# Hybrid decoder trunk: the first sixteen adaLN weight tiles loaded outside the weight ring, from two queues

## The diff under test

Sixteen tiles of a new buffer `first` lie in the memory that the FFN's `hidH` and others use later. SyncE loads the even tiles into it, with the first FFN unit after tile 10; ScalarE's queue loads the odd ones, between the prompt and the parameter loads. Four semaphores count four tiles each. The ring then holds no tile of these blocks, so six FFN units come into it at once. The splits of the first three units come later in the order of ScalarE and VectorE. Some semaphores are merged, and the transposes of one helper are done in another order.

```diff
 def load_order():
     groups = {unit_at(l, stage, place) + LOOK: n for (l, stage, place), n in ADA_FIRST.items()}
-    out = [("a", n) for n in range(4)] + [("m", n) for n in range(LOOK)] + [("a", n) for n in range(4, 16)]
+    out = []
     for n in range(NL * UNITS):
-        if n >= LOOK:
-            out.append(("m", n))
+        out.append(("m", n))
...
+            first = sb("first", [P, FIRST, UC], c=c0)
+        first_in = [sem(f"first_in{i}") for i in range(FIRST // 4)]
...
# SyncE
+                if n < FIRST:
+                    sp.dma_start(first[:, n], src).then_inc(first_in[n // 4], 16)
+                else:
+                    load(sp, "a", n, raw[:, raw_of("a", n)], src)
...
-            for kind, n in LOADS:
+            for n in range(0, 12, 2):
+                ada_load(n)
+            in_load(0, 0, 0)
+            for n in range(12, FIRST, 2):
+                ada_load(n)
+            for kind, n in LOADS[1:]:
...
# TensorE, ada_units
-                    has_landed(pe, "a", n)
-                    src = raw[:, raw_of("a", n), :].rearrange("p (b j i) -> p j b i", j=4, i=32)
+                    if n < FIRST:
+                        pe.wait_ge(first_in[n // 4], 64)
+                        tile = first[:, n, :]
+                    else:
+                        has_landed(pe, "a", n)
+                        tile = raw[:, raw_of("a", n), :]
+                    src = tile.rearrange("p (b j i) -> p j b i", j=4, i=32)
...
# ScalarE, after the two loads of the prompt and before the parameter loads
+            for n in range(1, FIRST, 2):
+                l, k = ADA_BLOCKS[n // 8]
+                kt = n % 8
+                act.dma_start(first[:, n], w_ada[l, kt * P:(kt + 1) * P, k * D:(k + 1) * D]).then_inc(first_in[n // 4], 16)
...
+            root(0, 0)
+            root_copy(0, 0)
             for k in range(LOOK):
                 split_hi(act, k)
-            root(0, 0)
-            root_copy(0, 0)
             apply_norm(0, 0)
...
# VectorE
-            for k in range(LOOK):
-                split_lo(dve, k)
             inverse_root(0, 0)
             normed_samples(0, 0)
             for p_ in range(4):
                 normed(0, 0, p_)
-            for b in range(2):
-                to_mod(b)
+            split_lo(dve, 0)
+            to_mod(0)
+            to_mod(1)
             wait(dve, "mod_ready", 0, 1)
             gains(0, 0)
             scale_samples(0, 0)
-            for p_ in range(4):
+            split_lo(dve, 1)
+            low(0, 0, 0)
+            split_lo(dve, 2)
+            for p_ in range(1, 4):
                 low(0, 0, p_)
```

More of the change, by code:

```diff
@@ L31 @@
 WARM = 10
+FIRST = 16
 UW = NT + 10
@@ L373, in trunk @@
                 ("u_s", 3 * KT), ("u_hi", 3 * KT), ("u_lo", 3 * KT), ("shift_hi", 3), ("te_s", HY // 2), ("sil_done", HY // 2), ("hid_f", HY // 2),
-                ("fb", 8), ("fb_s", 8), ("conv_base", 4), ("uf", KT),
+                ("fb", 8), ("fb_s", 8), ("conv_base", 4),
                 ("root_q", 3), ("rec_q", 3), ("spread_q", 3),
@@ L399, in trunk @@
         set_mask = sem("set_mask")
[L400 to L403, removed]
+        alpha_in = sem("alpha_in")
         dve_seq = sem("dve_seq")
@@ L552, in ada_load @@
                 kt = n % 8
-                load(sp, "a", n, raw[:, raw_of("a", n)], w_ada[l, kt * P:(kt + 1) * P, k * D:(k + 1) * D])
+                src = w_ada[l, kt * P:(kt + 1) * P, k * D:(k + 1) * D]
+                if n < FIRST:
+                    sp.dma_start(first[:, n], src).then_inc(first_in[n // 4], 16)
+                else:
+                    load(sp, "a", n, raw[:, raw_of("a", n)], src)
             def in_load(L, f, k):
@@ L733, in final_T @@
             def final_T(k):
-                wait(pe, "uf", 0, k)
+                pe.wait_ge(fin_act, k + 1)
                 for t in range(2):
@@ L745, in ca_sums @@
             def ca_sums(L):
-                pe.wait_ge(wca_in, (L + 1) * 16)
+                pe.wait_ge(alpha_in, (L + 1) * 80)
                 for j in range(4):
@@ L756, in alpha @@
                 wait(pe, "ca_done", L)
-                pe.wait_ge(wal_in, (L + 1) * 64)
-                pe.wait_ge(set_zero, 1)
+                pe.wait_ge(set_pool, 4)
                 for jj in range(2):
@@ L815, in sample_T @@
                         rows_ = slice(0, P) if br == "A" else slice(64 * (g // 2), 64 * (g // 2) + 64)
[L816 to L821, removed]
+                        k_ = K[br][rows_, 2 * p_ + g // 2 if br == "A" else p_, NT - 32:NT]
+                        mm(AUX[bank][32 * g:32 * g + 32, p_ * w:p_ * w + kw], k_, ident[rows_, rows_], start=True, stop=True)
+                for p_ in range(2):
+                    for g in range(4):
+                        last = mm(AUX[bank][32 * g:32 * g + 32, p_ * w + kw:(p_ + 1) * w], V[br][:, 2 * p_ + g // 2, NT - 32:NT],
+                                  ident[:, :], start=True, stop=True)
                 last.then_inc(S[br + "_sT"], 1)
@@ L1060, in _ @@
             group_done(pe, NL - 1, "out1", KT - 1)
-            pe.wait_ge(fin_act, 1)
+            pe.wait_ge(fin_act, KT + 1)
             for t in range(2):
@@ L1084, in _ @@
             g.memset(qs[:, :, :], 0.0)
-            g.memset(wal[:, :], 0.0).then_inc(set_zero, 1)
+            g.memset(wal[:, :], 0.0).then_inc(set_pool, 1)
             n_mask = [1]
@@ L1141, in mixer @@
                 else:
-                    pool.wait_ge(set_zero, 1)
-                g.dma_start(wca[:, :, :], w_in[L, :, C_CA:C_CA + 32].rearrange("(k p) n -> p k n", p=P)).then_inc(wca_in, 16)
+                    pool.wait_ge(set_pool, 4)
+                g.dma_start(wca[:, :, :], w_in[L, :, C_CA:C_CA + 32].rearrange("(k p) n -> p k n", p=P)).then_inc(alpha_in, 16)
                 for j in range(4):
-                    g.dma_start(wal[32 * j:32 * j + 16, :], gla_w_alpha[lx].rearrange("o r n -> (o r) n")).then_inc(wal_in, 16)
+                    g.dma_start(wal[32 * j:32 * j + 16, :], gla_w_alpha[lx].rearrange("o r n -> (o r) n")).then_inc(alpha_in, 16)
                 wait(pool, "x_ready", L, 2 * KT - 1)
@@ L1337, in final_scaled @@
                 c = PC["fnorm"] + k
-                a(uf[:, k], x[:, k], ACT.Copy, scale=par_all[:, 0, c:c + 1]).then_inc(S["uf"], 1)
+                a(uf[:, k], x[:, k], ACT.Copy, scale=par_all[:, 0, c:c + 1]).then_inc(fin_act, 1)
             def mixer(L):
@@ L1553, in _ @@
                 a(stage[:, t, 0:512], bank[:, :], ACT.Copy, scale=rc[:, t:t + 1]).then_inc(fin_act, 1)
-                act.wait_ge(fin_act, 2 + t)
+                act.wait_ge(fin_act, KT + 2 + t)
                 act.dma_start(y_p[0, t * P:(t + 1) * P, 0:512], stage[:, t, 0:512]).then_inc(y_out, 16)
@@ L1569, in _, with V_, own @@
             dve.sem_inc(lo_done, SLOTS)
-            n0 = [0]
+            seq = [0]
+            def V_(ins):
+                ins.then_inc(dve_seq, 1)
+                seq[0] += 1
+            def own(L):
+                dve.wait_ge(dve_seq, seq[0])
             def st_(ins):
-                ins.then_inc(dve_set, 1)
-                n0[0] += 1
-                dve.wait_ge(dve_set, n0[0])
+                V_(ins)
+                own(0)
             dve.wait_ge(set_pe, 1)
@@ L1630, in _ @@
             dve.sem_inc(set_mask, 1)
[L1632 to L1640, removed]
             def to_mod(b):
@@ L2050, in mixer @@
                         evacuated(dve, L, "q", 3)
-                        dve.wait_ge(set_zero, 1)
+                        dve.wait_ge(set_pool, 4)
                         v.tensor_copy(qs[:, 0:4, 0:NB], Q["A"][:, :, T:NT]).then_inc(S["A_qs"], 1)
```

## The program it belongs to

```python
for l in range(DEPTH):
    mod = (c @ w_ada[l] + b_ada[l]).reshape(B, N_SUB, 3, D_MODEL)[:, :, :, None, :]
    h = ada_norm(x, norm_gain[l, 0], mod[:, 0, 0], mod[:, 0, 1])
    x = x + 0.5 * mod[:, 0, 2] * swiglu(h, w_ffn_in[l, 0], w_ffn_out[l, 0])
    h = ada_norm(x, norm_gain[l, 1], mod[:, 1, 0], mod[:, 1, 1])
    y, ... = mixer_block(h, ...)
    x = x + mod[:, 1, 2] * y
    h = ada_norm(x, norm_gain[l, 2], mod[:, 2, 0], mod[:, 2, 1])
    x = x + 0.5 * mod[:, 2, 2] * swiglu(h, w_ffn_in[l, 1], w_ffn_out[l, 1])
# ada_norm(x, g, shift, scale) = rmsnorm(x, g) * (1 + scale) + shift
```

## Baseline

| | |
|---|---|
| median of 3 runs | 1533.81 us (1533.71 to 1533.85) |
| profiled execution, its own time | 1533.24 us |
| its span | 1531.3 us |
| mean granted TensorE clock | 0.996 |
| TensorE busy | 1498.2 us (98%) |
| VectorE busy | 931.0 us (61%) |
| ScalarE busy | 786.1 us (51%) |
| DMA | 317.27 MB, mean 207 GB/s |
| first slice of 40: TensorE busy, in tenths | 4 |

### Profiler output for the unedited kernel

How to read it: one execution, slowest core, us unless ns; L and a number is a source line. 1 busy time by engine, 2 the same in 40 slices (tenths; PEclk the granted TensorE clock), 3 DMA queues, 4 the chain that set the end, 5 groups by cost and what they waited for, 6 DMA issues and landing times.

```text
span 1531.3 us, 31276 instructions
## 1 busy us (share of the span) xinstructions
PE 1498.2 (98%) x13094; PEld 1405.4 (92%) x13094; DVE 931.0 (61%) x1632; ACT 786.1 (51%) x1268; POOL 63.7 (4%) x95
## 2 busy tenths in 40 slices
PE   4999999999999999999999999999999999999998
PEld 2899999998998999999999999999988898999997
DVE  3455546786865677455466545577776667755543
ACT  2444434775536566445355444467644555744443
POOL 3000000000010010000000000000001000000000
PEclk9999999999999999999999999999999999999999
DMA  7778887597586665898957879777768666578561
GB/s 247 218 229 247 248 243 218 165 256 222 148 228 184 195 179 144 231 262 238 255 174 212 240 224 277 215 194 209 216 170 217 180 192 204 147 225 231 166 185 53
DMA packets 457726, 317.27 MB, mean 207 GB/s; under 512 B 10580, under 2 KB 434940, under 8 KB 457587
## 3 DMA queue, kind: packets, MB, share of 16 engines
q1 hardware_dynamic: 451952, 299.44, 68.8%
q0 software_dynamic: 4576, 14.05, 3.3%
q10 hardware_dynamic: 1058, 1.79, 0.3%
HBM read 307.00 MB, written 8.31 MB: 206 GB/s over the span
## 4 chain that ended last, share of the span: by engine, by line
PE 95%; DVE 2%; DMA 2%; issue 0%; ACT 0%; ACTq 0%; DVEq 0%
PE bank L502 29%; PE bank L503 27%; PE bank L504 27%; PE bank L643 4%; PE bank L799 3%; DMA raw<-in_w_ada 1%; PE bank L878 1%; PE bank L655 1%; DMA stage<-in_x_prompt 1%; DVE wlo L467 1%; PE bank L855 0%; PE bank L836 0%; PE bank L892 0%; PE bank L821 0%; PE bank L913 0%
## 5 line engine op out<-in xcount | busy, mean ns | idle before, releaser
L467 DVE TENSOR_TENSOR wlo<-raw,whi 128x1024 fp32r<-128x1024 f32 (+1 forms) x436 | 517.5, 1199 | 404.0 <-ACT whi L459 403.6
L502 PE MATMUL bank<-hH,whi 128*128 128x264 f32 x2048 | 590.3, 288 | 1.1 <-DVE hL L1562 1.0
L503 PE MATMUL bank<-hL,whi 128*128 128x264 f32 x2048 | 580.7, 284 | 0.0
L504 PE MATMUL bank<-hH,wlo 128*128 128x264 f32 x2048 | 580.0, 283 | 0.0
L459 ACT ACTIVATE whi<-raw 128x1024 fp32r<-128x1024 f32 (+1 forms) x436 | 443.7, 1034 | 200.1 <-PE bank L504 169.6
L502 PEld LDWEIGHTS bank<-hH,whi 128*128 128x128 f32 x2048 | 385.7, 188 | 26.5 <-issue 21.0
L503 PEld LDWEIGHTS bank<-hL,whi 128*128 128x128 f32 x2048 | 386.1, 189 | 0.0
L504 PEld LDWEIGHTS bank<-hH,wlo 128*128 128x128 f32 x2048 | 384.2, 188 | 0.0
L502 PE MATMUL bank<-hidH,whi 128*128 128x264 f32 x704 | 203.6, 289 | 0.0
L503 PE MATMUL bank<-hidL,whi 128*128 128x264 f32 x704 | 199.9, 284 | 0.0
L504 PE MATMUL bank<-hidH,wlo 128*128 128x264 f32 x704 | 199.9, 284 | 0.0
(11 more groups left out here) (311 smaller groups left out, 1717.2 us busy)
## 6 DMA issues: line engine op xcount, KB each, us to landing
raw<-in_w_ffn_in SPq DMA_DIRECT2D x176, 512.0 KB, 5.4
raw<-in_w_ada SPq DMA_DIRECT2D x144, 512.0 KB, 4.3
raw<-in_w_in SPq DMA_DIRECT2D x120, 512.0 KB, 4.6
raw<-in_w_ffn_out SPq DMA_DIRECT2D x64, 512.0 KB, 6.3
raw<-in_w_ffn_out SPq DMA_DIRECT2D x32, 384.0 KB, 6.4
raw<-in_w_out SPq DMA_DIRECT2D x16, 512.0 KB, 5.0
out<-st POOLq DMA_DIRECT2D x12, 512.0 KB, 4.3
st<-in_state_hgrn POOLq DMA_DIRECT2D x8, 512.0 KB, 5.8
```

The costliest lines, as they stand in the source:

```text
L467: nc.vector.tensor_tensor(wlo[:, s, 0:w], raw[:, r, 0:w], whi[:, s, 0:w].bitcast(F), ALU.subtract).then_inc(lo_done, 1)
L502: nc.tensor.matmul(out, a, rh, start=start, stop=False)
L503: nc.tensor.matmul(out, a, rl, start=False, stop=False)
L504: return nc.tensor.matmul(out, b, rh, start=False, stop=stop)
```

## On the chip

The kernel needs nearly the same time, 0.43% less.

| | before | after |
|---|---|---|
| median | 1533.85 us (5 runs) | 1526.93 us (5 runs, 1526.34 to 1528.15) |
| ratio after / before | | 0.9957, 95% interval 0.9942 to 0.9971 |
| profiled execution: time, span | 1533.24, 1531.3 us | 1528.15, 1526.3 us |
| mean granted TensorE clock | 0.996 | 0.992 |
| TensorE busy | 1498.2 us | 1486.5 us |

A forecast was written before the change was run, and what follows sets the result against it. The prediction took the prologue before as bound by the six-slot ring; after, parameters at 28.4 us plus 21.4 us put the first FFN matmul near 49.8 instead of 50.75 us, giving 1532.9 us, range 1528.5 to 1537.0.

The forecast's parts named there:

- the other edits, merged semaphores and the reordered transposes: Edits of the change besides the new tile loading; the prediction took their effect as nothing.
- A gain of 0.95 us: In the prologue, the first FFN matmul was to start near 49.8 us instead of 50.75 us.
- The 24 small parameter loads, queued behind the odd tiles, hold TensorE up.: In the prologue, TensorE waits for parameter loads queued behind two stage loads and eight tiles on ScalarE's queue, 5.3 MB.
- They land at 28.4 us.: Parameter loads in the prologue: 10.6 MB move first on two equal queues, 26 us at about 410 GB/s.
- The way to slower: ScalarE's queue gets a third of the bandwidth; parameters land near 33 us, matmul starts near 54.5, time 1537.5 us.
- From there 21.4 us to the first FFN matmul.: Serial prologue path after the parameters land: transposes, tiles 4 to 11, norm steps, one split and a last 5.2 us.
- faster tiles: adaLN tiles in the prologue at 0.64 us, as seen for some, would give 2 us more.
- the squares: Term of the serial prologue path between tiles 4 to 7 and tiles 8 to 11, put at 2.0 us.
- the spread of the root: Term of the serial prologue path after tiles 8 to 11, put at 2.0 us.
- the normalising multiplies: Term of the serial prologue path after the rstd copy and before the one split, put at 2.6 us.
- VectorE's setup of the parameters: Chain of about 6.5 us in the prologue, said to run beside TensorE's and not end last.
- Only a shift of that matmul moves the end.: From the first FFN matmul, at 50.75 us before, TensorE is nearly always busy, so only shifting it changes the time.

## Afterwards

### Why the prediction was wrong

The whole change took the kernel from 1533.85 to 1526.93 us; 1532.9 us was forecast, with a range from 1528.5 to 1537.0 us.

**The main cause, and the step that failed.** The prediction took "the other edits, merged semaphores and the reordered transposes" as nothing. The reordered transposes are the whole gain. Put alone into the kernel before they gave 1525.52 us against 1533.38 us on the same chip, a ratio of 0.9950 (0.9936 to 0.9963). In branch C of each mixer, sixteen matmul calls transpose the last columns of K and V. K's use 64 rows of TensorE's array and V's 128, and they alternated: the block took 4.49 us. Eight of K and then eight of V take 0.93 us. Two layers give 7.1 us. What costs is the change of rows, not the alternation of K and V: with K and V alternating as before but K transposed over 128 rows too, the block took 0.84 us and the kernel 1526.05 us. The old order changes between 64 and 128 rows 15 times inside the block, the new one once, so by estimate a change cost about 3.56 / 14 = 0.25 us here. The Trainium skill, TensorEngine Tiling (Array Packing), section Key Properties, says: "Changing tiling mode (not just tile) drains the TensorE". The trace agrees in that the change of mode costs, while the eight grouped calls of K, four on rows 0 to 63 and four on rows 64 to 127, take 0.43 us together; that it is a drain is not to be seen in it.

How could this have been seen? The trace of before has the sixteen calls of branch C at 4.49 us a layer, and the same sixteen of branch A, whose K has 128 rows, in about 1 us (from 318.18 us to the next matmul at 319.22 us). TensorE counts as busy throughout (100.00 of the 100 us from 300 to 400 us), so no wait and no idle time points there; only the distance from one start to the next does. The prediction asked its questions of the prologue alone.

**The prologue: right that it gives about nothing, wrong in sign.** A gain of 0.95 us was forecast. With the transposes put back as they were, the rest of the change took 1534.68 us, 1.3 us more than before (ratio 1.0008, 1.0000 to 1.0017). That the forecast missed by no more was in part luck: the parameter loads landed 3.95 us later than forecast, the path behind them was 2.2 us shorter, and about 1.4 us were lost after it, so that errors of both signs met. Its steps, by the changed kernel's trace:

- *The 24 small parameter loads, queued behind the odd tiles, hold TensorE up.* Right: it idles 13.03 us for them. With these loads issued ahead of the odd tiles in the changed kernel it did not wait for them, the first FFN matmul came at 45.69 instead of 51.55 us, and the kernel took 1520.51 us.
- *They land at 28.4 us.* They landed at 32.35 us. The sum took 10.6 MB at 410 GB/s; up to 32.35 us the core moved 347 GB/s x 32.35 us = 11.2 MB. The bytes account for about 1.5 us of the 3.95, the rate for the rest: SyncE's queue, through with its tiles, went on with the 512-byte rows of the FFN weights, and the rate was 344 GB/s in 25 to 30 us and 288 in 30 to 35. The kernel before shows the same two rates with SyncE's queue nearly alone: 412 GB/s in 35 to 40 us, when it moved mostly adaLN tiles, and 295 GB/s in 46 to 50 us, with the FFN weights. The Trainium skill, DMA: Bandwidth & Descriptors, section Queues, rings and completion order, says that each DMA engine takes turns between the queues for which it has work; the trace agrees in that both queues' loads advance together, 5.75 MB on SyncE's and 5.47 MB on ScalarE's up to 32.35 us, where the last of the small loads, issued by 20.6 us, lands.
- *The way to slower: ScalarE's queue gets a third of the bandwidth, the parameters land near 33 us and the matmul starts near 54.5.* The share was not a third: 5.47 of the 11.2 MB were that queue's own. The loads did land near 33 us, but for the reasons above, and the matmul started at 51.55 us.
- *From there 21.4 us to the first FFN matmul.* It took 51.55 - 32.35 = 19.2 us. Tiles 8 to 11 took 1.90 us instead of 3.6; the prediction had named faster tiles as a possible gain. From start to start the squares took 1.28 us and the spread of the root 1.15 us, instead of 2.0 each; the spread had been read where the granted clock was 0.50 (1.98 us in the kernel before) and ran here at 1.00. The other terms took more: the normalising multiplies 2.91 us instead of 2.6, and the stretch from the end of the split to the FFN 5.63 us instead of 5.2.
- *VectorE's setup of the parameters, 6.5 us, runs beside TensorE's work and does not end last.* Its length was right (33.15 to 39.47 us), but it did end last: TensorE was through with tile 11 at 39.63 us and idled 0.59 us, because VectorE took up the reciprocal `rq` that the spread needs only at 39.60 us, after its setup. With the parameter loads ahead of the odd tiles this wait was 2.27 us.
- *Only a shift of that matmul moves the end.* This missed about 1.4 us: the matmul starts 0.80 us later, but the 28th matmul of the FFN starts 2.23 us later, and at 371 us the kernel is 2.20 us behind. TensorE had finished its warm-up matmuls (twenty on a buffer of ones, issued before the FFN) at 47.70 us and idled for 3.84 us; the granted clock then was 0.50 (1.2 GHz) from 52 to 56 us and back at 1.00 by 58 us, and in 54 to 56 us 11 matmuls ran where the kernel before ran 19. The kernel before ran its warm-up matmuls until 50.67 us, right up to the FFN, and stayed at 1.00.

The merged semaphores and the new order of the splits were not tried by themselves. The two parts add up: the transposes' -7.1 us and the prologue's +2.2 us make -4.9 us at the last squares, where the traces differ by 4.93 us. So nothing is left for the small edits behind the prologue; inside its +2.2 us they are not told apart from the loading.

### What to carry to other kernels

Put matmuls with the same number of rows next to each other, or widen the narrow ones to the rows of their neighbours when the numbers allow it; look for the cost in the distance between starts, as the busy time hides it. Read every hunk of a diff against the trace, the ones outside its headline too. When large loads are put on a queue, put the small loads that an in-order engine waits for ahead of them.

### What the runs showed of the hardware

- A change between 64-row and 128-row matmuls cost about 0.25 us by the estimate above, at full clock (granted clock 1.00 from 372 to 379 us), and widening a transpose from 64 to 128 rows cost nothing: the block took 0.84 us instead of the 0.93 us of the grouped order.
- The first four adaLN tiles, 32 matmul records, took 1.93 us in the changed kernel (from 17.39 us) and 3.64 us in the kernel before (from 16.49 us), with the granted clock at 1.00 from 15 to 20 us in both. The change is not the cause: with the old loading and only the transposes reordered they took 1.93 us, and with the new loading and the old transposes 3.64 us. The granted clock does not account for the two durations either; what does stays open.
- Some operations of VectorE took longer while GpSimd was building its masks. In the kernel before GpSimd was done with them at 38.2 us, and the operation that forms the norm's gain took 0.23 us:

```profile
46.99 0.23 DVE L1671 SCALAR_TENSOR_TENSOR Gs<-mod,par_all 128x72 f32<-128x72 f32 x1
```

In the changed kernel GpSimd was at work beside it, and the same operation took 0.50 us:

```profile
45.16 3.83 POOL L1111 TENSOR_TENSOR mask<-mask 128x128 f32<-128x128 f32 x6
...
47.52 0.50 DVE L1684 SCALAR_TENSOR_TENSOR Gs<-mod,par_all 128x72 f32<-128x72 f32 x1
```

With the parameter loads ahead of the odd tiles GpSimd's mask operations ran until 42.07 us: the gain at 41.66 us took 0.50 us, and the multiply behind it, at 42.27 us, 0.23 us, where in the changed kernel, beside GpSimd, it took 0.42 us. But an addition at 46.32 us of the changed kernel took 0.23 us in the same stretch as the masks. No run took the two apart, so that GpSimd is the cause is only argued.
